# Conditioning sums shared between VectorE and TensorE at the start, and one evacuation routine for the whole expert up-projection

### Which function is being tuned?

```python
ada = silu(c) @ ada_w + ada_b                        # 1024 -> 6 x 1024
sh1, sc1, g1, sh2, sc2, g2 = jnp.split(ada, 6, axis=-1)
u = rms_norm(h, norm1_g) * (1 + sc1) + sh1
z = u @ w_in                                         # gated recurrence and convolution, then w_out
h = h + g1 * (merged @ w_out)
u2 = rms_norm(h, norm2_g) * (1 + sc2) + sh2
# peer_layer: product-key routing picks 128 of 16384 experts for a token, with a gate each
act = gelu(u_tab[experts] @ u2)
h = h + g2 * sum(gate * act * v_tab[experts])
# second block: two attention layers, biased by rel_bias[t5_bucket(...)], with an MLP behind each
```

### Which lines change?

In the start, VectorE sums all eight panels of scale but only the even four of shift; the odd four go to TensorE, which multiplies them by a column of silu(c) into one row of two PSUM banks. ScalarE copies that row to SBUF (`ada_row`), and TensorE adds it in when it reduces the shift sums. The tables of the relative bias are loaded, multiplied and stored ahead of the statistics of the first norm instead of behind them, and the norm's reciprocal root stands behind the seventh panel instead of the eighth. ScalarE rounds the first four weight panels behind `high_x(0)`, where two of them stood ahead of it. The two lambda sums move from behind `low_x(0)` into `bounds`.

In the last 16 up panels, `early_last`, with four buffers and four semaphores, goes, and `early`, with one buffer, takes its place. The first eight panels carry the four gate stores, as before. Then ScalarE issues the gate loads of groups 0 and 1 and all eight fetches of group 0, of which the last four each wait for a product of VectorE; the other eight up panels follow in a loop, then a wait for all stores, and the first fetches of group 1.

```diff
@@ -181,6 +181,7 @@
         lm = arena[:, 18944:19968].bitcast(U32).rearrange("p (a b) -> p a b", a=8)
         osc = view(25120, T)
         ada_front = view(4096, 2, 1024)
+        ada_row = arena[0:1, 6144:7168]
         ada_in_buf = [view(24096, 1, 1024), view(26020, 1, 1024)]
         ada_sum = [sq[:, 7, :], act_out[:, 0, :]]
         ulo = part_x
@@ -256,7 +257,7 @@
         gemm_done = sem("gemm_done")
         bank_free = [sem(f"bank_free{i}") for i in range(BANKS)]
         x_in, c_in, in_ready = sem("x_in"), sem("c_in"), sem("in_ready")
-        cols_in = sem("cols_in")
+        cols_in, tabs_in, row_sb = sem("cols_in"), sem("tabs_in"), sem("row_sb")
         dve_step, ones_set = sem("dve_step"), sem("ones_set")
         sq_ready, u_ready = sem("sq_ready"), sem("u_ready")
         stat_done, rs_ms, rs_sqrt = sem("stat_done"), sem("rs_ms"), sem("rs_sqrt")
@@ -281,7 +282,6 @@
         hot_ready, gmm_done, g_evac, g_out = (sem(n) for n in (
             "hot_ready", "gmm_done", "g_evac", "g_out"))
         a_out = sem("a_out")
-        a_last = [sem(f"a_last{i}") for i in range(4)]
         a_in = [sem(f"a_in{i}") for i in range(4)]
         vt_done, vt_sb = sem("vt_done"), sem("vt_sb")
         g_in = [sem(f"g_in{i}") for i in range(2)]
@@ -399,14 +399,14 @@
                     square_sum(r, k)
 
 
-            pe.wait_ge(ones_set, 1)
-            stat(0, [sq[:, k, :] for k in range(KT)], sq_ready, 0)
-            pe.wait_ge(c_in, 16 * 5)
+            pe.wait_ge(tabs_in, 32)
             for tab in range(2):
                 for half in range(2):
                     last = t_.matmul(ps[0:16, 2 * tab + half, :], rbs[:], ohs[:, tab, half * 512:half * 512 + 512],
                                      start=True, stop=True)
             last.then_inc(tab_done, 1)
+            pe.wait_ge(ones_set, 1)
+            stat(0, [sq[:, k, :] for k in range(KT)], sq_ready, 0)
 
             def ada_columns(bank, sums):
 
@@ -414,9 +414,25 @@
                     last = t_.matmul(ps[:, bank, o:o + 1], sums(o), ones[:, 0:1], start=True, stop=True)
                 last.then_inc(ada_done, 1)
 
-            for s in range(2):
-                pe.wait_ge(gemm_done, 8 * s + 8)
-                ada_columns(5 + s, lambda o: ada_front[:, s, o * P:(o + 1) * P])
+            pe.wait_ge(gemm_done, 8)
+            ada_columns(5, lambda o: ada_front[:, 0, o * P:(o + 1) * P])
+
+            pe.wait_ge(silu_c, 1)
+            for n in range(9, 16, 2):
+                pe.wait_ge(w_slot[n % RING], 16 * (n // RING + 1))
+                for half in range(2):
+                    if half:
+                        pe.wait_ge(gemm_done, n)
+                    last = t_.matmul(ps[0:1, 6 + half, :], small[:, n - 8:n - 7],
+                                     ring[:, n % RING, 4 * half:4 * half + 4, :].rearrange("p a b -> p (a b)"),
+                                     start=(n == 9), stop=(n == 15))
+                last.then_inc(gemm_done, 1)
+            pe.wait_ge(row_sb, 2)
+            pe.wait_ge(ada_evac, 1)
+            for o in range(8):
+                t_.matmul(ps[:, 5, o:o + 1], ada_front[:, 1, o * P:(o + 1) * P], ones[:, 0:1], start=True, stop=False)
+                last = t_.matmul(ps[:, 5, o:o + 1], ada_row[:, o * P:(o + 1) * P], ones[0:1, 0:1], start=False, stop=True)
+            last.then_inc(ada_done, 1)
             pe.wait_ge(tab_sb, 4)
 
             def ada_set(h):
@@ -738,8 +754,10 @@
         @block.scalar
         def _(act):
             act.dma_start(cc[:], cols).then_inc(cols_in, 16)
+            for dst, src in ((ohs, oh), (rbs[:], rel)):
+                act.dma_start(dst, src).then_inc(tabs_in, 16)
             act.dma_start(hT[:], xT).then_inc(x_in, 16)
-            for dst, src in ((cst[:], consts), (ohs, oh), (rbs[:], rel), (lm, lmask), (lam, blam)):
+            for dst, src in ((lam, blam), (cst[:], consts), (lm, lmask)):
                 act.dma_start(dst, src).then_inc(c_in, 16)
 
             def taken(q8, j):
@@ -806,18 +824,18 @@
             s_.activation(small[:, 0:8], cc[:, COLS["c"]:COLS["c"] + 8], ACT.Silu).then_inc(silu_c, 1)
             act.wait_ge(lb_sem, 1)
             s_.activation(lbt[:, 0:16], lbt[:, 0:16], ACT.Exp).then_inc(lb_sem, 1)
-            act.wait_ge(ones_set, 1)
-            norm(0)
-
             act.wait_ge(tab_done, 1)
             for n in range(4):
                 s_.activation(gtab[:, n // 2, (n % 2) * 512:(n % 2) * 512 + 512], ps[0:16, n, :], ACT.Copy, scale=-1.0).then_inc(tab_sb, 1)
             act.wait_ge(tab_sb, 4)
             act.dma_start(btab.rearrange("s h x -> h s x"), gtab).then_inc(tab_dram, 16)
-            for j in range(2):
-                high(Q_HEADS, j)
+            act.wait_ge(ones_set, 1)
+            norm(0)
+            act.wait_ge(gemm_done, 16)
+            for half in range(2):
+                s_.activation(ada_row[:, T * half:T * half + T], ps[0:1, 6 + half, :], ACT.Copy).then_inc(row_sb, 1)
             high_x(0)
-            for j in (2, 3):
+            for j in range(4):
                 high(Q_HEADS, j)
             for j in range(2):
                 taken(Q_HEADS, j)
@@ -1009,6 +1027,11 @@
                                           ps[:, 6 + par, :].rearrange("p (a b) -> p a b", a=4), ACT.Copy).then_inc(g_evac, 1)
                         early(tt * PER_TILE + c + 3, j)
                 act.wait_ge(g_evac, tt * 32 + 34)
+            for n in range(4 * (GROUPS - PER_TILE * TT // 2)):
+                if n % 2 == 0:
+                    store_gates(TT - 1, n // 2)
+                early(PER_TILE * TT + n // 4, n % 4)
+
             def gates(g, par):
 
                 for k in range(8):
@@ -1060,36 +1083,18 @@
                     taken(q, j)
                     high(q, j + 3)
 
-            def early_last(n):
-
-                b4, j = PER_TILE * TT + n // 4, n % 4
-                act.wait_ge(gemm_done, 8 * Q_PEER + 4 * b4 + j + 1)
-                if n >= 4:
-                    act.wait_ge(a_last[j], 16 * (n // 4))
-                s_.activation(st[:, j, :], ps[:, j, :], ACT.Gelu).then_inc(bank_free[j], 1)
-                high(Q_PEER + b4 // 2, 4 * (b4 % 2) + j + 3)
-                act.wait_ge(bank_free[j], b4 + (2 * Q_PEER + 1))
-                act.dma_start(adram[4 * b4 + j:4 * b4 + j + 1].rearrange("n p t -> p n t"), st[:, j:j + 1, :]).then_inc(a_last[j], 16)
-
-            for n in range(4 * (2 * GROUPS - PER_TILE * TT)):
-                if n in (0, 2, 4, 6):
-                    store_gates(TT - 1, (2, 3, 0, 1)[n // 2])
-                if n == 10:
-                    act.wait_ge(g_out, 272)
-                    gates(0, 0)
-                    act.wait_ge(a_out, 16 * 8 + 16)
-                    for j in range(4):
-                        fetch(0, j, first=True)
-                if n == 12:
-                    gates(1, 1)
-                early_last(n)
-                if n >= 13:
-                    for j in ((4, 5), (6, 7), ())[n - 13]:
-                        fetch(0, j)
+            act.wait_ge(g_out, 272)
+            gates(0, 0)
+            gates(1, 1)
+            act.wait_ge(a_out, 16 * 8 + 16)
+            for j in range(8):
+                fetch(0, j, first=j < 4)
+            with act.Fori(0, GROUPS - PER_TILE * TT // 2) as i:
+                for j in range(4):
+                    early(i + (GROUPS + PER_TILE * TT // 2), j)
+            act.wait_ge(a_out, 16 * (8 * GROUPS) + 16)
             for j in range(4):
                 fetch(1, j)
-            for j in range(4):
-                act.wait_ge(a_last[j], 16 * (2 * GROUPS - PER_TILE * TT))
             q = Q_PEER + GROUPS
             stored_down(q, 0, 0)
             with act.Fori(0, GROUPS // 2 - 2) as i:
@@ -1352,10 +1357,7 @@
                 S.done(v_.reciprocal(lbt[:, 16:24], lbt[:, 16:24]))
                 S.done(v_.tensor_tensor(small[:, 8:16], lbt[:, 0:8], lbt[:, 16:24], ALU.mult))
                 S.done(v_.tensor_scalar(small[:, 16:24], small[:, 8:16], -1.0, 1.0, ALU.mult, ALU.add))
-
-            def lambdas():
-
-                ve.wait_ge(c_in, 16 * 5)
+                ve.wait_ge(c_in, 16 * 3)
                 for n in range(2):
                     S.done(v_.tensor_tensor_reduce(out=lamt[:], in0=lam[:, 2 * n, :], in1=lam[:, 2 * n + 1, :], scale=1.0, scalar=0.0,
                                                    op0=ALU.mult, op1=ALU.add, accum_out=lamc[:, n:n + 1]))
@@ -1379,7 +1381,7 @@
                 v_.tensor_tensor(to, ps[:, bank, 0:8], ada_bias(nth * 8), ALU.add).then_inc(ada_evac, 1)
 
             ve.wait_ge(silu_c, 1)
-            for n in range(16):
+            for n in (*range(8), *range(8, 16, 2)):
                 s, k = n // 8, n % 8
                 ve.wait_ge(w_slot[n % RING], 16 * (n // RING + 1))
                 rows = ring[:, n % RING].rearrange("p a b -> p (a b)")
@@ -1390,22 +1392,21 @@
```

(13 more changed lines are left out.)

### What did one profiled run look like?

How to read it: one execution, slowest core, us unless ns; L and a number is a source line. 1 busy time by engine, 2 the same in 40 slices (tenths; PEclk the granted TensorE clock), 3 DMA queues, 4 the chain that set the end, 5 groups by cost and what they waited for, 6 DMA issues and landing times.

```text
span 3986.9 us, 49853 instructions
## 1 busy us (share of the span) xinstructions
PE 3768.0 (95%) x17004; PEld 2969.3 (74%) x17004; DVE 2175.1 (55%) x3579; ACT 1338.2 (34%) x1850; POOL 1375.0 (34%) x588
## 2 busy tenths in 40 slices
PE   6999997899999999999999998999899989988998
PEld 5888775688888888878888886854588868357886
DVE  5676897416676676267777774035363310536441
ACT  3454222233434434321111112256322232653221
POOL 1221342333343333344444442410244434123442
PEclk8999998999999999999999999989999999999999
DMA  5324321224454554676556651221122222212222
GB/s 194 133 95 164 121 90 58 74 90 119 130 191 145 175 167 149 211 242 191 183 182 192 194 163 64 95 68 38 48 96 96 95 75 94 71 41 80 96 95 79
DMA packets 266639, 486.55 MB, mean 122 GB/s; under 512 B 16721, under 2 KB 148177, under 8 KB 266097
## 3 DMA queue, kind: packets, MB, share of 16 engines
q1 hardware_dynamic: 81936, 299.93, 23.6%
q10 hardware_dynamic: 184580, 184.95, 14.3%
HBM read 415.48 MB, written 84.02 MB: 125 GB/s over the span
## 4 chain that ended last, share of the span: by engine, by line
PE 86%; DVE 5%; issue 4%; ACT 2%; DMA 1%; DVEq 0%; POOL 0%; ACTq 0%; SPq 0%; POOLq 0%
PE ps L350 24%; PE ps L351 24%; PE ps L352 24%; PE ps L566 3%; PE ps L639 3%; PE ps L657 2%; PE ps L388 1%; DVE ps L1552 1%; PE ps L647 1%; PE ps L450 1%; DVE sq L1317 1%; PE ps L366 1%; PE ps L367 1%; PE ps L365 1%; DMA ring<-panels 1%
## 5 line engine op out<-in xcount | busy, mean ns | idle before, releaser
L1873 POOL TENSOR_TENSOR ring_r<-ring,high_w 128x1024 fp32r<-128x1024 f32 x552 | 1349.2, 2445 | 2445.7 <-ACT high_w L754 1958.4
L350 PE MATMUL ps<-uT_r,high_w 128*128 128x512 f32 x2752 | 1102.8, 401 | 68.8 <-DVE sq_r L1329 39.3
L352 PE MATMUL ps<-uT_r,ring_r 128*128 128x512 f32 x2752 | 1080.4, 393 | 0.0
L754 ACT ACTIVATE high_w<-ring 128x1024 fp32r<-128x1024 f32 x440 | 463.4, 1056 | 1102.0 <-PE ps L352 956.3
L351 PE MATMUL ps<-sq_r,high_w 128*128 128x512 f32 x2048 | 801.9, 392 | 0.0
L351 PE MATMUL ps<-part,high_w 128*128 128x512 f32 x1856 | 735.4, 396 | 0.0
L350 PEld LDWEIGHTS ps<-uT_r,high_w 128*128 128x128 f32 x2752 | 523.2, 190 | 192.0 <-issue 76.3
L350 PE MATMUL ps<-part,high_w 128*128 128x512 f32 x1536 | 613.2, 399 | 6.7 <-issue 6.7
L352 PE MATMUL ps<-part,ring_r 128*128 128x512 f32 x1536 | 607.0, 395 | 0.0
L352 PEld LDWEIGHTS ps<-uT_r,ring_r 128*128 128x128 f32 x2752 | 521.8, 190 | 111.7
L351 PEld LDWEIGHTS ps<-sq_r,high_w 128*128 128x128 f32 x2048 | 387.9, 189 | 78.2
(11 more groups left out here) (269 smaller groups left out, 3985.8 us busy)
## 6 DMA issues: line engine op xcount, KB each, us to landing
ring<-panels SPq DMA_DIRECT2D x568, 512.0 KB, 3.4
gdram<-arena ACTq DMA_DIRECT2D x16, 2048.0 KB, 10.2
arena<-gdram ACTq DMA_DIRECT2D x128, 256.0 KB, 5.1
arena<-adram ACTq DMA_DIRECT2D x128, 256.0 KB, 2.7
adram<-act_out ACTq DMA_DIRECT2D x112, 256.0 KB, 3.8
arena<-ada_rest ACTq DMA_DIRECT2D x32, 512.0 KB, 4.3
strips_dram<-btab ACTq DMA_DIRECT2D x4, 3584.0 KB
arena<-strips_dram ACTq DMA_DIRECT2D x32, 448.0 KB, 3.2
```

The costliest lines, as they stand in the source:

```text
L350: t_.matmul(out, wh, xh, start=(k == 0), stop=False)
L352: last = t_.matmul(out, wl, xh, start=False, stop=(k == KT - 1))
L754: s_.activation(high_w[:, j % RING], ring[:, j % RING], ACT.Copy).then_inc(hi_ready, 1)
L1873: g_.tensor_tensor(ring_r[:, j], ring[:, j], high_w[:, j], ALU.subtract).then_inc(lo_ready, 1)
```

### What were the times without the change?

| what | value |
|---|---|
| time, median of 3 runs | 3988.74 us (3982.88 to 3989.82) |
| profiled execution: its time, its span | 3988.74 us, 3986.9 us |
| busy share: TensorE (PE), weight load (PEld), VectorE (DVE), ScalarE (ACT), GpSimd (POOL) | 95%, 74%, 55%, 34%, 34% |
| share of the chain that ended last | PE 86%, DVE 5%, issue 4%, ACT 2%, DMA 1% |
| ScalarE rounding of one panel (L754) | 1056 ns mean |
| VectorE, one conditioning panel weighted and added (L1390), in the timeline of the start | 1.28 us |
| GpSimd low part of one panel (L1873) | 2445 ns mean |
| VectorE building a product: multiply (L1672), round (L1312), subtract (L1313) | 688, 1536, 1471 ns mean |

### What was expected?

The prediction took TensorE to bound both places, through the chains that feed it: conditioning sums at the start, ScalarE at the up-projection's end. 12.5 + 13, about 26 us later, gave 4014 us, range 4003 to 4026.

### Did it help?

The edit cost 1.1% of the run time.

The changed kernel takes 4030.86 us (median of 4, 4026.58 to 4033.82) where the kernel before took 3987.58 us in the same comparison: ratio 1.0109, interval [1.0092, 1.0127], 43 us slower. The forecast was 4014 us, with a range up to 4026 us: the direction was right, the loss was forecast 17 us too small, and the time lies 5 us above the range.

A forecast was written before the change was run, and what follows sets the result against it.

The forecast's parts named there:

- The start: Start of the kernel: shift 2 to 9 us later, then late weight-panel rounding 7 us; sum 9 to 16 us later.
- the middle of 12.5 us: Start of the kernel: the 12.5 us entered in the total for a delay of 9 to 16 us.
- 3.6 us more for these instructions: Last sums of the start: 32 instead of 16 TensorE instructions, 3.6 us more at the old pace.
- Four panel steps, 5.1 us: Start: four of the eight shift steps leave VectorE, worth 4 x 1.28 = 5.1 us by the table.
- The stand behind loads and fetches: Late up-projection: ScalarE issues loads and fetches, waits for products from about 1689 to near 1718 us; TensorE idles some 18 us.
- VectorE's four products: Late up-projection: ScalarE waits until VectorE has built four products, which took up to 3 us each under load.
- What the single buffer and the later loads cost: End of the up-projection: slower single-buffer stores and the later loads give back 2 us.
- 18 + 2 - 6.7 = 13 us: Up-projection term: some 18 us TensorE idling, 2 us for stores and loads, less the 6.7 us that goes; net 13 us.
- The idle time that goes: End of the up-projection: TensorE's existing wait of 6.7 us goes.
- The sum: Whole kernel: start 12.5 us plus up-projection 13 us, about 26 us; 4014 us, chance of slower 0.89.

### Why the direction was right and the size too small

The main cause: in the last 16 up panels ScalarE, which alone rounds the next weight panel, stands 26 us behind gate loads and fetches that wait for VectorE's products, and TensorE has only three panels in hand. The whole change cost 43 us. With the changed up-projection alone the kernel took 4011.93 us against 3989.24 us, 22.7 us more; with the new order alone, four store buffers kept, it took 4004.34 us, 15.1 us more. The changed start alone cost 14.3 us (4003.54 us).

- **The start.** Forecast: the shift 2 to 9 us late, the first weight panel 7 us later again, 9 to 16 us together. The trace of the changed kernel has 9.0 us (56.32 against 47.29 us for the first activation piece) and 6.8 us (8.56 us from there to the first product, where it was 1.75 us), 15.8 us in all, within the forecast; the middle of 12.5 us was 3 us low. Putting the parts back one after the other splits the start alone, whose first product was 17.5 us late in its own trace (66.56 against 49.04 us): rounding two panels ahead of the activations brought 6.8 us, putting the statistics ahead of the bias table 4.3 us, 1.0 us is a difference between two traces that no edit explains, and 5.4 us are left for the sharing between VectorE and TensorE and the small moves with it. Of these 5.4 us the last panel is summed 1.4 us later (44.86 against 43.42 us), the row is copied and read 1.1 us later, and, in the run with both parts put back, 32 instructions take 6.45 us where 16 took 3.6 us. The forecast had 3.6 us more for these instructions, at the old pace; but the 16 had run at a granted clock of 0.50 and the 32 ran their first 2.7 us at 1.00, and only then at 0.51. Four panel steps, 5.1 us, did leave VectorE, but the panels still came one behind the other: VectorE waits for TensorE's sum of the odd panel before it takes the next even one, and TensorE waited 1.67 us for the last panel to be loaded. That the late rounding also costs its 6.8 us in the measured time was not shown: with the two panels rounded first the kernel was 14.2 us slower than the kernel before, and without 14.3 us.

- **The stand behind loads and fetches.** Forecast: ScalarE stands from about 1689 to 1718 us, 29 us, and TensorE idles some 18 us. With the changed order and four store buffers ScalarE stood 26 us and TensorE waited 15.9 us: this step held. One reading in it was off: VectorE's four products were said to take up to 3 us each, where the trace before has between 1.9 and 6.1 us for one (multiply, round and subtract together); in the changed kernel each took 1.9 us.

- **What the single buffer and the later loads cost: the step that failed.** Forecast: slower stores through the single buffer and the later loads cost 2 us together. In the changed kernel they cost TensorE some 11 us: its longest wait was 22.0 us in place of the 15.9 us with four buffers, and it waited another 4.9 us at the first down panels (4.2 us with four buffers).

  With one buffer, each GELU waits for the store of the one before it to land. A 256 KB store that ScalarE issues right behind a 2 MB gate store lands late: the four such stores of the changed kernel took 7.2 to 8.8 us from issue to landing, the four between them and behind them 2.1 to 4.1 us. It was so in the kernel before (6.6 to 7.8 us, against 3.6 to 3.7 us), where four buffers hid it; so the trace before had the price that the forecast left out. The eighth GELU, the last ahead of the gate loads, therefore started 7.3 us later than seven panels of 5.44 us behind the first one (1715.30 and 1669.94 us), and this lateness comes on top of the stand. With the single buffer in the old order, the kernel took 3997.97 us, 8.7 us more than the kernel before: there ScalarE had caught up when the first gate loads were due, but two GELUs waited 5.37 and 5.54 us for stores issued right behind gate loads, and the last products came late.

  The 4.9 us are the wait for the fourth down panel:

```profile
1798.25 0.80 PE L350 MATMUL ps<-part,high_w 128*128 128x512 f32 x1 [4.92 <-POOL ring_r L1874]
```

  ScalarE rounds that panel only behind the wait for all stores, the first four fetches of group 1 and the next eight gate loads, whose issue took 10.07 us. Fetches and loads stood in this place in the kernel before too, where no such wait is seen: TensorE itself had begun the down panels 6.7 us late, and the issue of the loads took 5.29 us.

  So 18 + 2 - 6.7 = 13 us should have been 27.4 - 6.7 = 20.7 us of idle time in the changed kernel; with the changed up-projection alone it was 25.5 - 6.7 = 18.8 us, and 22.7 us in the time. The clock adds to it: in the changed kernel TensorE ran 4.4 us at a granted clock of 0.51 behind each of its two long waits (the lower of its two levels, 1.2 of 2.4 GHz), where the kernel before had one such stretch (0.50). At ten products of 0.43 us in place of 0.23 us, the second stretch is worth some 2 us, an estimate from these rows.

  The Trainium skill, in "DMA: Bandwidth & Descriptors", section "Issuing engines are not separate DMA queues", says that transfers of all issuing engines run on the same 16 DMA engines and interleave. The trace agrees on the sharing: from 1660 to 1715 us ScalarE's transfers took 62.9% and SyncE's panels 26.0% of the time of the 16 engines, 286 GB/s in all. That total does not explain the late stores: over the same panels the kernel before moved 313 GB/s.

- **The idle time that goes.** Forecast: the 6.7 us ahead of the first down panel vanish. They did, since the products of the first group are ready early; the 4.9 us above came in their place.

- **The sum.** 14.3 us and 22.7 us, measured alone, make 37 us; both together cost 43 us with an interval from 37 to 51 us. The kernel came out slower, to which the forecast gave 0.89; the range ended 5 us short, mainly by the 2 us that were some 11 us, so that the up-projection cost 22.7 us and not 13 us.

### What carries over to other kernels?

An in-order engine that feeds another one must not block on that engine's distant consumers: count what the fed engine has in hand (here three panels of 5.4 us) and compare it with the longest stretch of issues and waits that stands in one piece (here 26 us). The number of store buffers is set by the slowest landing in their stage, here that of a small store issued right behind a large one (7.2 to 8.8 us), and not by the median over the kernel (3.9 us); read it in the trace before the change, where spare buffers hide it. Moving half of a sum to another engine gained nothing here, as each half waited for the other in turn; look at what the joining of the halves costs, too (here 32 instructions and a copied row, 4 us of the 5.4 us).

### What did the runs show of the hardware?

Adding a single row cost as much as adding a full tile. In the last sums a weight load of 1 x 128 took as long as one of 128 x 128 (the line's load instructions in the changed kernel: count, shortest, median and longest ns):

```profile
L434 PEld LDWEIGHTS ps<-ones,arena x16: 181/184/328, 51.0 to 55.7; 1*128 1x128 f32 x16
...
L433 PEld LDWEIGHTS ps<-ones,arena x16: 186/189/333, 50.6 to 55.2; 128*128 128x128 f32 x16
```

The Trainium skill, in "TensorE: Matmul & The Clock Gate", section "LDWEIGHTS (loading the stationary operand)", says that the time goes by the columns and not by the rows; the trace agrees, 184 and 189 ns.

And TensorE's granted clock fell to the lower of its two levels (1.2 of 2.4 GHz) while the engine ran these narrow instructions without a gap. Busy time by stretch in the changed kernel (stretch, its length, busy us of the five engines, granted clock, share of the DMA engines, GB/s):

```profile
50.60:54.90 4.30, 4.25 (x28) 4.05 (x28) 0.00 (x0) 0.00 (x0) 0.00 (x0) 1.00 0.62 226
54.90:56.10 1.20, 1.18 (x6) 1.07 (x5) 0.00 (x0) 0.00 (x0) 0.00 (x0) 0.51 0.00 0
64.80:68.40 3.60, 3.52 (x8) 2.84 (x9) 0.00 (x0) 0.32 (x1) 3.60 (x2) 0.50 0.00 0
68.40:72.00 3.60, 3.60 (x17) 2.98 (x16) 0.00 (x0) 0.00 (x0) 3.38 (x2) 0.97 0.02 5
```

It was 1.00 up to 54.9 us, 0.51 behind that, though TensorE shows 1.18 us busy of 1.20 us; and the first products of the heads ran at 0.50, 8 in the stretch where the next one had 17. The kernel before ran its last sums at 0.50 throughout (43.4 to 47.1 us) and its first products at 0.52, so the low clock of the first products is no part of the loss.
